# A transformer step in fp32: prompt bias replicated in DRAM, and transposes in place of products with a reversing matrix

### Which function is being tuned?

```python
for window, dil in DILATIONS:                 # (128, 1), (512, 4), (2048, 16)
    delta = qi - kj
    bias = jnp.transpose(rel_bias[t5_bucket(delta * dil)].astype(jnp.float32), (2, 0, 1))
    valid = (delta >= 0)[None] & (delta <= blk)[None] & (mk >= 0)
    sc = jnp.einsum("brnqhe,brnkhe->brnhqk", qs, kk) * scale + bias
    sc = jnp.where(valid[None, None, :, None], sc, -jnp.inf)
    m = jnp.max(sc, axis=-1, keepdims=True)
    p = jnp.exp(sc - m)
    l = jnp.sum(p, axis=-1, keepdims=True)
    o = jnp.einsum("brnhqk,brnkhe->brnqhe", p / l, vv)
    lse = (m + jnp.log(l))[..., 0]
return combine_by_denominator(outs, lses).astype(dtype)
```

### Which lines change?

The prompt bias is written as 2048 rows, and reversing products become transposes.

The table is no longer written as it is. Its 384 words around distance zero are written once for each of 128 queries and 16 heads, as rows of 384 words; row q of a bias tile is then read with a step of 383 words, which gives the queries in natural order. GpSimd issues the write behind the root of the first query norm, and SyncE waits for it at step 17 rather than step 5, together with the loads that stood behind that wait. The reversing matrix is gone, and the tiles that it turned go through the transpose. The bias tile in SBUF keeps its size, and the additions to it are as before.

```diff
+SKEW = 384
...
-                sp.dma_start(bias_p[p % 2], bass.AP(tensor=bias_d.tensor, offset=p * 2 * TABLE + DIST0 - 255,
-                                                    ap=[[1, P], [TABLE, 2], [1, 256]])).then_inc(bp_loaded[p % 2], 16)
+                sp.dma_start(bias_p[p % 2], bass.AP(tensor=bias_p_d.tensor, offset=2 * p * P * SKEW + P - 1,
+                                                    ap=[[SKEW - 1, P], [P * SKEW, 2], [1, 256]])).then_inc(bp_loaded[p % 2], 16)
...
                 if s == 5:
                     x_tile(2)
+                if s == 17:
                     sp.wait_ge(tab_out, 16)
                     window_bias(0)
                     window_bias(1)
                     sp.wait_ge(rows_out, 16 * NQ)
                     sp.wait_ge(dset, 2)
                     sample_bias(0)
...
-                    if kind in (1, 3) and t < 2:
-                        last = mm(ps[:, 3 + n % 2, t * P:(t + 1) * P], src, c("flip"), start=True, stop=True)
-                    else:
-                        last = tr(ps[:, 3 + n % 2, t * P:(t + 1) * P], src, ident)
+                    last = tr(ps[:, 3 + n % 2, t * P:(t + 1) * P], src, ident)
...
                     for a in range(0, 384, 128):
-                        last = mm(ps[:, 3 + k, a:a + 128], sc_p[k][:, a:a + 128], c("flip"), start=True, stop=True)
+                        last = tr(ps[:, 3 + k, a:a + 128], sc_p[k][:, a:a + 128], ident)
...
-            pool.dma_start(bias_d, table[:, :]).then_inc(tab_out, 16)
...
             rsqrt(4, st_nr[:, 0:24], st_n[:, 0:24])
+            pool.dma_start(bias_p_d.rearrange("(h q) n -> h q n", h=H),
+                           table[:, DIST0 - 255:DIST0 - 255 + SKEW].unsqueeze(1).to_broadcast([H, P, SKEW])).then_inc(tab_out, 16)
             rsqrt(5, st_nr[:, 0:24], st_n[:, 0:24])
...
-    scratch = {"bias_d": ((H, TABLE), F32), "bias_q_d": ((P, PAST + NQ), F32)}
+    scratch = {"bias_p_d": ((H * P, SKEW), F32), "bias_q_d": ((P, PAST + NQ), F32)}
```

More of the change, by code:

```diff
@@ L96 @@
 _at = 0
-for _n, _w in (("ident", 128), ("gx", 16), ("flip", 128), ("ones", 128), ("ltri", 128), ("iota", 64),
+for _n, _w in (("ident", 128), ("gx", 16), ("slots", 128), ("ones", 128), ("ltri", 128), ("iota", 64),
                ("gmix", 16), ("gmem", 16), ("bs", 4), ("bss", 4), ("gff", 16), ("wr", KT * 36), ("wst", 4 * 128), ("wsbd", 4 * 64),
@@ L122, in hybrid_step @@
                 relb_d, onehot_d, w_gu, w_dn, mst_d, o_y, o_k, o_v, o_va, o_mk, o_mv,
-                bias_d, bias_q_d):
+                bias_p_d, bias_q_d):
     with ExitStack() as ctx:
@@ L261, in hybrid_step @@
         assert done + 9 * P + 1024 <= NCST
-        pm = field(cst, CST["flip"][0], 3, P)
+        pm = field(cst, CST["slots"][0], 3, P)
         actT = field(stat, 184, 2, SLOTS)
@@ L2031, in constants @@
     c["ident"][:] = np.eye(P)
-    c["flip"][:] = np.eye(P)[::-1]
     c["ones"][:] = 1
```

### Where does the old version spend its time?

The page is one execution under the profiler, slowest core; times in us unless marked ns, Lnnn a source line. Parts: engine busy times, 40 slices in busy tenths (PEclk is TensorE's granted clock), DMA queues, the critical chain, the costliest instruction groups (busy, mean ns, idle before and its releaser), DMA issues.

```text
span 1126.4 us, 17412 instructions
## 1 busy us (share of the span) xinstructions
PE 1039.1 (92%) x7225; PEld 589.5 (52%) x7225; DVE 546.9 (49%) x1076; ACT 202.6 (18%) x463; POOL 43.1 (4%) x40
## 2 busy tenths in 40 slices
PE   8998999999999999999999998998996879787887
PEld 3686876666666666677777543333332323232232
DVE  3765555555544566475534135544443434343432
ACT  1022103131212331311101112121211111111112
POOL 0030110001100000000000000000000000000000
PEclk9998999999999999999999999999999999998999
DMA  9899648989999999733957459999999999999995
GB/s 323 341 280 262 246 152 350 358 338 348 352 415 410 380 358 367 306 143 119 336 216 279 169 221 388 429 415 428 427 428 427 427 429 428 429 428 427 427 426 223
DMA packets 38981, 384.54 MB, mean 341 GB/s; under 512 B 4911, under 2 KB 7599, under 8 KB 10895
## 3 DMA queue, kind: packets, MB, share of 16 engines
q1 hardware_dynamic: 36336, 375.83, 83.4%
q0 software_dynamic: 1568, 5.62, 2.0%
q10 hardware_dynamic: 1008, 2.10, 0.5%
HBM read 375.63 MB, written 7.90 MB: 340 GB/s over the span
## 4 chain that ended last, share of the span: by engine, by line
PE 68%; DMA 20%; DVE 7%; ACT 2%; issue 2%; POOL 0%; SPq 0%; ACTq 0%; DVEq 0%; POOLq 0%
PE ps L620 24%; DMA arena<-w_gu 15%; PE ps L612 7%; PE ps L1092 6%; PE ps L1019 5%; PE ps L1130 4%; PE ps L813 4%; PE ps L1111 3%; PE ps L602 3%; PE ps L780 3%; DMA arena<-x_rows 3%; DMA arena<-w_proj 2%; DVE cst L1900 1%; PE ps L1135 1%; PE ps L796 1%
## 5 line engine op out<-in xcount | busy, mean ns | idle before, releaser
L620 PE MATMUL ps<-arena 128*128 128x256 f32 x1456 | 333.7, 384 | 4.4 <-DVE arena L1435 4.4
L620 PEld LDWEIGHTS ps<-arena 128*128 128x128 f32 x1456 | 272.3, 191 | 53.4 <-issue 17.3
L1092 PE MATMUL ps<-arena,cst 128*32 128x512 f32 x1024 | 127.0, 631 | 30.7 <-DMA arena<-w_gu 29.1
L1900 DVE STREAM_TRANSPOSE cst<-ps 128x512 f32<-128x512 f32 x31 | 22.2, 717 | 177.0 <-PE ps L1019 177.0
L612 PE MATMUL ps<-arena 128*64 128x256 f32 x832 | 101.3, 385 | 0.0
L1092 PEld LDWEIGHTS ps<-arena,cst 128*32 128x32 f32 x1024 | 32.3, 113 | 115.8 <-issue 77.9
L1019 PE MATMUL ps<-arena,cst 128*32 128x512 f32 x768 | 90.6, 605 | 0.5 <-DVE cst L1829 0.5
L1111 PE MATMUL ps<-arena,stat 128*32 128x512 f32 x512 | 61.6, 598 | 23.3 <-DVE stat L1904 23.2
L612 PEld LDWEIGHTS ps<-arena 128*64 128x64 f32 x832 | 55.1, 136 | 38.5 <-issue 15.4
L1408 DVE TENSOR_TENSOR arena<-arena 128x512 f32<-128x512 f32 x52 | 35.7, 687 | 54.7 <-PE ps L620 39.5
L1930 DVE COPY arena<-ps 32x512 f32<-32x512 f32 x62 | 42.9, 691 | 38.7 <-PE ps L1111 37.4
(11 more groups left out here) (286 smaller groups left out, 973.0 us busy)
## 6 DMA issues: line engine op xcount, KB each, us to landing
arena<-w_gu SPq DMA_DIRECT2D x64, 2048.0 KB, 29.6
arena<-w_dn SPq DMA_DIRECT2D x32, 2048.0 KB, 28.5
arena<-w_proj SPq DMA_DIRECT2D x43, 1024.0 KB, 7.8
arena<-kc SPq DMA_DIRECT2D x16, 2048.0 KB, 10.3
arena<-vc SPq DMA_DIRECT2D x16, 2048.0 KB, 9.6
arena<-w_o SPq DMA_DIRECT2D x16, 1024.0 KB, 4.9
arena<-kc SPq DMA_DIRECT2D x8, 1024.0 KB, 9.1
arena<-vc SPq DMA_DIRECT2D x8, 1024.0 KB, 10.0
```

What stands on the lines that cost most here:

```text
L620: last = mm(psum[:, regions(v)[j - 1]], left[a], right[:, a], start=first and opens and a == 0, stop=final and a == 1, skip_group_check=True)
L1092: last = mm(ps[g:g + 32, 0, :], xgT[:, s % 2, kt, :], w[:, k, :], start=kt < 4, stop=kt >= KT - 4)
```

### How fast was the old version?

| | before |
|---|---|
| time, median of 3 runs | 1120.66 us (1120.45 to 1120.8) |
| profiled execution, its own time | 1128.33 us |
| profiled span | 1126.4 us |
| TensorE matmuls busy | 1039.1 us, 92% of the span |
| VectorE, ScalarE busy | 49%, 18% |
| DMA | 384.54 MB, mean 341 GB/s |
| chain that ended last | TensorE 68%, DMA 20%, VectorE 7% |
| granted TensorE clock, mean | 0.986 |

### What was expected?

TensorE was taken to set the pace from 125 to 460 us, with DMA full at 180 to 200 us. 1120.7 - 7.1 (transposes) + 1.2 (DMA-bound loss) + 0.7 (stall) = 1115.5 us, range 1112.5 to 1121.

### Did it help?

Run time went up by 1.7%.

The changed kernel takes 1140.87 us (median, 1139.14 to 1142.69), the kernel before in the same rounds 1120.73 us: a ratio of 1.0171, 95% interval 1.0159 to 1.0183. It is 20 us slower.

A forecast was written before the change was run, and what follows sets the result against it.

The forecast's parts named there:

- The gain of the transposes: TensorE's chain, 125 to 460 us: 64 turned tiles become one-instruction transposes, each saving 0.11 us, 7.1 us in all.
- The DMA-bound loss of 1.2 us: Where DMA engines are full and weights arrive no sooner: a few tenths to 2 us of the saving lost, 1.2 summed.
- the price of the write: At about 119 us: 3.1 MB from 16 partitions, 12.6 us of all engines by queue 0's average, landing near 133 to 138.
- its way to the slower side: Write at the sample rows' rate lasts to 145 us, weights stall TensorE 8 us: 1122 to 1124 us; all slower 0.12.
- The stall: TensorE waiting for weights needed at 145.76 us, issued after SyncE's wait: 0.7 us expected, 8 us if the write is slow.
- The 39%: DMA engines' busy share in the stretch of the write, taken as 39% from the kernel before.

### Why was the prediction wrong?

**Main cause.** The changed kernel is 20 us slower because its 3.1 MB write, read from 16 neighbouring partitions of SBUF, lands only after 34.7 us and until then keeps all DMA engines busy at a low rate, in the stretch in which the weights of the token projections come. Weights under way then land late, and SyncE, which waits for the write's end, issues the next ones late. TensorE stands 3.80 and 15.17 us for them. With only the write made small again the changed kernel took 1115.26 us in place of 1140.87; with as many rows of the same size read from 128 partitions, and the wait 12 steps later, 1115.05 us.

**The account.** From the root of the first query norm on GpSimd to that of the first key norm the changed kernel takes 60.1 us, with the small write 33.9 us. The 26.1 us between them are the two stands (19.0 us), two blocks of 28 matmuls at a lower granted clock behind them (9.26 and 8.07 us in place of 6.31 each, 4.7 us), and a wait for the key norm of 2.95 us in place of 0.64 (2.3 us): 26.0 us. Less the 7 us of the transposes this is 19 us of the 20 measured, in one profiled execution of each kernel.

**The gain of the transposes was right.** The prediction took 0.11 us for each of 64 turned tiles, 7.1 us. The transposes alone gave a ratio of 0.9935 (0.9915 to 0.9955), which is 7.3 us less, interval 5.0 to 9.5. A product in fp32 stands in the trace as two instructions, a transpose as one; six turns went from 1.34 to 0.66 us. The DMA-bound loss of 1.2 us that was taken off is too small for these runs to show.

**The step that failed is the price of the write.** The prediction priced 3.1 MB by the average of GpSimd's queue before, 5.62 MB in 22.5 us of all engines, and got 12.6 us. Measured, the queue's share went from 2.0% of 1126.4 us to 4.3% of 1139.6 us, 26.5 us for 3.0 MB, and the landing took 34.7 us. The average was the wrong row, since most of its bytes are stores read from 128 partitions. The nearest row in kind was in the trace: the sample rows, eight writes of 128.5 KB each that GpSimd issues one behind another and that also leave the 16 partitions of the table. The prediction had them as its way to the slower side and gave all slower outcomes 0.12, so it ranked them below an average. It also read them too low: it took about 8 us for 1 MB, from a median of 6.3 us to landing. In the kernel before, the eight issues in GpSimd's timeline, and the first and the last of them in the DMA view of their own windows (us to landing):

```profile
59.68 3.89 POOL L1978 DMA_DIRECT2D bias_q_d<-arena  x8 [0.29 <-POOL stat L1963]
...
bias_q_d<-arena POOLq DMA_DIRECT2D x1, 128.5 KB, 3.2
...
bias_q_d<-arena POOLq DMA_DIRECT2D x1, 128.5 KB, 11.3
```

The last is issued at 63.1 us and lands at 74.4, so 1.05 MB took 14.7 us beside other loads; by that 3.15 MB would be 44 us, an estimate from this row. On its slower path the prediction had the write end at 145 us, and it did end at 144.7, but by luck: it was issued at 110.0 us and not near 119, and took 34.7 us and not some 26. The issue came forward because the root before it did, from 114.0 us to 111.3 with the transposes alone and to 107.0 with the moved loads and a small write.

**The stall was undersized even on that path.** The prediction put 8 us on it and 1122 to 1124 us. It counted only weights issued late. It left out that weights issued ahead of the wait share the full engines (the stand of 3.80 us came from a block issued at 111.72 us that took 21.2 us to land, where the block issued at 103.61 us took 4.8), that the weights behind the wait also stand behind 2.5 MB of bias and keys and need 10.49 us, and that the 28 matmuls behind each stand run at a granted clock of 0.67 and 0.78. With the wait and the bias loads moved 12 steps later the kernel still took 1131.63 us: by the ratios, of 26 us over the small write some 15 stay, with the hold of the engines, and some 11 go, with the order. The order costs this only behind a slow write: behind the small one it costs nothing that shows.

**The room on the DMA engines was misread.** The 39% is that of 125 to 140 us. The prediction had the write start at about 119 us, and from there to 125 us the engines of the kernel before were 93% busy at 363 GB/s:

```profile
119.00:125.00 6.00, 6.00 (x31) 5.15 (x28) 5.75 (x10) 0.00 (x0) 0.00 (x0) 1.00 0.93 363
```

And a low share leaves room only for a transfer that uses the engines well. In the changed kernel they were 97 and 99% busy at 169 and 129 GB/s from 120 to 140 us.

**Why the source partitions matter.** 2048 rows of 1.5 KB landed in 34.7 us from 16 neighbouring partitions, in 19.3 us from 16 that lie 8 apart, and in 14.6 us from 128, each beside other traffic: 91, 163 and 215 GB/s by 3.15 MB over the landing. So it is neither row size, nor count of rows, nor the queue, nor the number of partitions alone. The first was read from the table's tile and the other two from a constant tile; no run read 16 neighbouring partitions of the constant tile, so that the neighbourhood explains all of the step from 19.3 to 34.7 us is likely and not shown. The Trainium skill, SBUF — State Buffer, section "Door 1: The DMA port swizzle", states that DMA bandwidth depends on how many of 16 ports the partitions reach, and gives 104 GB/s measured for partitions 0 to 15 (4 ports). By its formula partitions 0, 8, ... 120 reach 8 ports, and 128 partitions reach all 16. The order of the three landings agrees with that rule, and the 91 GB/s, beside other traffic, lies near its figure; the ports themselves are not seen in any trace here.

**What stays open.** Moving wait and loads from step 5 to 17 took them out of a crowded stretch: TensorE's idle time near 98 us fell from 2.16 us (transposes alone) to 0.75 us (small write). The medians, 1116.39 and 1115.26 us, don't show a gain. Three profiled executions (with the transposes alone, with the write read from 128 partitions, and with the wait 12 steps later) have a wait of about 3.2 us for a key cache at 317 to 328 us, and the others have 0.6 us or none; why was not looked into, and it is a reason why small differences of the totals say little here.

### What carries over to other kernels?

Price a transfer by the row that is most like it, above all in the partitions that it reads or writes in SBUF, not by the average of its queue, and take a row of several transfers from the first issue to the last landing, not by the median of one: replicating from 16 neighbouring partitions cost 26.5 us of all DMA engines, twice what the average said. Ask then what else is under way, since a slow transfer holds up the weights beside it as well as those behind its wait. And a stand of TensorE of 19 us cost 26 us, because the clock and the chain behind it add their part.

### What did the runs show of the hardware that was not expected?

- A write from 16 partitions landed in 34.7 us where they are neighbours and in 19.3 us where they lie 8 apart, in another tile.
- DMA engines show as 99% busy at 129 GB/s and as 100% busy at 415 GB/s; the busy share doesn't tell how well they are used.
- The granted clock was 0.67 over the 28 matmuls behind a stand of 3.80 us, 0.50 from 150 to 160 us, in a stand of 15.17 us, and 0.78 behind that; the two blocks of 28 matmuls took 9.26 and 8.07 us in place of 6.31, some of their time at 1.2 GHz.
